# The last key block of a hybrid decoder layer, one own-token block later

## What was changed

The last key block (number 5) comes after own block 10, not 9. Own block 11 is then the only one between it and the mixing. The passing slots leave the ring at the first unit of own block 12 (unit 76), not of own block 13 (unit 80).

```diff
-KEYS_AFTER = {2: 2, 5: 3, 7: 4, 9: 5}
+KEYS_AFTER = {2: 2, 5: 3, 7: 4, 10: 5}
...
-            if key_of(step, numbers) == ("own", FIRST["abr"], 0):
+            if key_of(step, numbers) == ("own", FIRST["abr"] - 1, 0):
                 branches = u
```

## The computation

```python
h = rms_norm(x, norm_mix)
z = h @ w_in
aq, ak, av, mqk, mv, mo, mi, mf, ga, gm = split_cols(z)
att = diff_attention(aq, ak, av, lam, slopes)      # 8 heads, two maps of 64 each; softmax over all keys
att = rms_norm(att, attn_norm) * (1.0 - lam_init)
mqk = silu(causal_conv(mqk, conv_w, conv_b))
hm = mlstm(mq, mk, mv, mi + b_igate, mf + b_fgate) # 4 heads
hm = rms_norm(hm, mlstm_norm) * sigmoid(mo)
y = sigmoid(ga) * (att @ w_attn_br) + sigmoid(gm) * (hm @ w_mlstm_br)
x = x + y @ w_out
# cross-attention on 256 memory tokens (w_cq, w_ckv, w_co)
# squared-ReLU MLP (w_up, w_down), then rms_norm(x, norm_final)
```

## The kernel as it stood

| | |
|---|---|
| measured, 3 runs | 971.98, 973.13, 973.6 us (median 973.13) |
| span of the profiled execution, slowest core | 950.2 us (its own time is not listed apart; the three runs above are the times) |
| spans of cores 0, 1, 4 to 7 | 923.2 to 930.8 us, granted clock 0.981 to 0.986 |
| spans of cores 2 and 3 | 950.2 us, clock 0.953 and 0.949 |
| TensorE busy | 822.1 us (87%) |
| DMA queue of the stream | 278.94 MB, 86.7% of 16 engines |
| chain that ended last | PE 61%, DMA 31%, DVE 5% |

### Its profile

The page is one execution under the profiler, slowest core; times in us unless marked ns, Lnnn a source line. Parts: engine busy times, 40 slices in busy tenths (PEclk is TensorE's granted clock), DMA queues, the critical chain, the costliest instruction groups (busy, mean ns, idle before and its releaser), DMA issues.

```text
span 950.2 us, 9166 instructions; the slowest of 8 cores (923.2 to 950.2 us)
## 1 busy us (share of the span) xinstructions
PE 822.1 (87%) x3908; PEld 436.1 (46%) x3908; DVE 198.9 (21%) x352; ACT 159.1 (17%) x274; POOL 39.2 (4%) x20
## 2 busy tenths in 40 slices
PE   4499999999999999989999999999877766575765
PEld 3357574656657498844664445333222212121212
DVE  3954523313121322234110012001100000000001
ACT  5514311313131322222000112111000000000000
POOL 2800000000000000014000000000000000000000
PEclk9899999988888889989999999999999899999999
DMA  8925769978492999799999999999999999999993
GB/s 276 320 83 183 225 218 289 340 246 275 132 310 91 327 343 340 232 306 345 346 341 332 342 342 338 342 345 340 338 343 346 342 340 344 339 345 335 343 340 147
DMA packets 39927, 281.61 MB, mean 296 GB/s; under 512 B 4560, under 2 KB 5200, under 8 KB 5840
## 3 DMA queue, kind: packets, MB, share of 16 engines
q1 hardware_dynamic: 39600, 278.94, 86.7%
q10 hardware_dynamic: 288, 2.10, 0.7%
HBM read 280.50 MB, written 0.52 MB: 296 GB/s over the span
## 4 chain that ended last, share of the span: by engine, by line
PE 61%; DMA 31%; DVE 5%; issue 1%; ACT 1%; SPq 1%; POOL 0%; DVEq 0%; ACTq 0%; POOLq 0%
DMA ring<-w_stream 29%; PE acc L713 23%; PE key L774 4%; PE key L775 4%; PE key L776 4%; PE fold L727 4%; PE fold L871 3%; PE key L921 3%; PE key L937 3%; DMA x_raw<-x_all 2%; DVE xg_lo L1238 2%; PE acc L710 1%; PE aux L853 1%; PE aux L852 1%; PE aux L851 1%; PE aux L830 1%
## 5 line engine op out<-in xcount | busy, mean ns | idle before, releaser
L713 PE MATMUL acc<-ring,hid 128*64 128x512 f32 x512 | 127.8, 624 | 64.1 <-DMA ring<-w_stream 62.6
L713 PE MATMUL acc<-ring,normT 128*64 128x512 f32 x544 | 124.4, 598 | 19.2 <-DMA ring<-w_stream 19.0
L774 PE MATMUL key<-xg_hi,w_hi 128*128 128x512 f32 x192 | 83.1, 433 | 26.7 <-DVE ring_low L1311 26.7
L1060 ACT ACTIVATE part<-acc 128x512 f32<-128x512 f32 (+1 forms) x50 | 29.8, 597 | 452.5 <-PE acc L713 444.9
L713 PEld LDWEIGHTS acc<-ring,hid 128*64 128x64 f32 x512 | 33.0, 140 | 154.3 <-DMA ring<-w_stream 105.5
L713 PE MATMUL acc<-ring,h_ext 128*64 128x512 f32 x384 | 100.7, 663 | 0.0
L775 PE MATMUL key<-xg_lo,w_hi 128*128 128x512 f32 x192 | 80.9, 422 | 0.0
L776 PE MATMUL key<-xg_hi,ring_low 128*128 128x512 f32 x192 | 80.7, 420 | 0.0
L713 PEld LDWEIGHTS acc<-ring,normT 128*64 128x64 f32 x544 | 36.4, 136 | 93.5 <-issue 68.0
L727 PEld LDWEIGHTS fold<-fold_eye,part 128*128 128x128 f32 x392 | 48.9, 195 | 37.3 <-issue 37.3
L774 PEld LDWEIGHTS key<-xg_hi,w_hi 128*128 128x128 f32 x192 | 40.0, 208 | 39.1 <-DVE ring_low L1311 27.2
(11 more groups left out here) (214 smaller groups left out, 736.7 us busy)
## 6 DMA issues: line engine op xcount, KB each, us to landing
ring<-w_stream SPq DMA_DIRECT2D x256, 1024.0 KB, 19.9
x_raw<-x_all SPq DMA_DIRECT2D x4, 1024.0 KB, 15.8
x_nat<-x_rows SPq DMA_DIRECT2D x4, 1024.0 KB, 15.1
memg<-mem_all ACTq DMA_DIRECT2D x2, 1024.0 KB, 14.7
x_ext<-x_own SPq DMA_DIRECT2D x1, 608.0 KB, 16.2
out<-normT SPq DMA_DIRECT2D x2, 256.0 KB, 2.5
dist<-tables SPq DMA_DIRECT2D x1, 256.0 KB, 19.8
select<-tables SPq DMA_DIRECT2D x1, 256.0 KB, 16.9
```

The costliest lines, as they stand in the source:

```text
L713: ins = nc.tensor.matmul(bank[acc][half:half + TOK, :], src[:, k, :], w, start=k < 2, stop=k >= nk - 2)
L774: nc.tensor.matmul(bank[f"key{m}"][:], hi, xg_hi[:, k, :], start=k == 0, stop=False)
L1060: nc.scalar.activation(part[n % 2][0:rows, :], bank[acc][0:rows, :], ACT.Copy).then_inc(used[acc], 1)
```

## Timing with the edit

Faster: a run takes 1.4% less time than it did.

| | before | after |
|---|---|---|
| median | 972.56 us (971.77 to 973.6, 4 runs) | 959.84 us (959.5 to 960.19, 4 runs) |
| ratio | | 0.9859, 95% interval 0.9835 to 0.9883 |
| span of the profiled execution, slowest core | 950.2 us | 957.7 us (its own time was 959.5 us) |

The change takes 12.7 us off the time, where a longer time was forecast. The two spans go the other way: the profiled execution of after is 7.5 us longer than that of before. A time and a span differ by 1.8 us in the profiled run of after, but by 22 us in what was known of before: its profiled execution wasn't like its timed ones. Nearly all that follows comes from that gap.

What follows compares the result with a forecast made beforehand. TensorE bounds the kernel around the mixing, the weight stream from its end. From last key block to mixing, 17.6 us become about 22; TensorE loses 4 to 6 us, nearly all reaching the end: 978.5 us, range 974.8 to 982.5.

Steps and rivals of the forecast that it cites:

- The waits before the mixing: Between last key block and mixing, the first x_nat cuts hold up ScalarE and VectorE; TensorE loses 4 to 6 us.
- nearly all: At the kernel's end: nearly all of TensorE's loss arrives, as the stream had at most 5 us idle in 350 to 400 us.
- The counter-effect: Ring before the later last key block: if the stream alone sets the end, 3 us return, 970 us; faster 0.08.
- The passing slots: In the ring: their earlier leave costs the stream little, as the unit behind them waits for the mixing anyway.

Runs made afterwards that it cites:

- the second set: The changed kernel, unaltered, timed again in turns with the old order on another chip: 959.05, 959.09, 982.13 and 1021.84 us against 968.65 to 977.61 us.

## Review

### Why the prediction was wrong

The forecast was 978.5 us, slower; measured were 959.84 us against 972.56 us.

**The main cause of the measured gain is TensorE's granted clock, not work or waits saved.** With a weight stream of zeros, every core at a mean clock of 0.972 or more in every run, the sign turns: the old order (last key block after own block 9) took 934.06 us, the new order 940.17 us. With the real weights, cores run in part of the time at a granted clock of 0.81, in low stretches of 120 to 160 us. On a chip where the old order took what it took at first (968.65 to 977.61 us), each of its 7 runs had cores of 963.5 to 975.8 us, 36 of 56, 32 of them at a mean clock of 0.886 to 0.898; the changed kernel had such long cores in 2 of 8 runs (6 of 64 cores). The other cores were at a mean clock above 0.91, and at 947.0 to 952.2 us (mean 948.6) in the old order and, in the set beside it, 949.1 to 959.1 us (mean 954.2) in the new one. The sum closes: the long cores of the old order have a median of 968.95 us, some 20 us above its others. Taking away those 20 us and adding the 6 us of the order leaves a gain of 14 us, where 12.7 and, in the second set, 14.2 us were measured. That the 20 us are one more low stretch is read from the mean clocks; no trace caught a core of the old order in such a run.

What a low stretch costs is seen in one execution of the old kernel: two cores with the same program, one at 0.81 from 190 to 330 us, one at full clock, 950.2 against 926.4 us. The Trainium skill, "TensorE: Matmul & The Clock Gate", Part 1, tells of a limiter that holds a die at 13/16 of the clock when three or more of its cores run dense matmuls, and that all-zero operands don't trip it. The traces agree in the level (0.81), and the runs with zeros (the weights alone) had no low stretch. The same section of the Trainium skill says that the limit stays while the load lasts. Here it ended after 120 to 160 us (in one execution the clock was at 1.00 again from 190 to 300 us, with TensorE busy for 108 of the 110 us), and in some executions only one pair of cores of a die had it; the measurement decides.

**The waits before the mixing: right, and too small on the cores that set the time.** The step said that ScalarE and VectorE would wait for the rows of x ahead of the softmaxes, that TensorE would meet a used score bank, and that it would lose 4 to 6 us. All these waits came. With zeros at full clock, four cores of the new order waited 0.8 to 1.1 us for the bank, and their mixing started 4.7 us later than in the old order, as forecast. On the other four, the slowest, the bank took 3.5 to 4.0 us, and the mixing started 9.7 us later; beside these, 3.8 us were waits for the softmax weights and their split, against 1.6 us in the old order. Between the slowest cores of each order it was 9.1 us. Two terms were missed. First, TensorE's work was slower after the waits, as the granted clock fell in them to 0.50, the lower of its two levels (1.2 GHz): a group of eight small matmuls took 1.94 us instead of 1.10, and a mix matmul 0.52 us instead of 0.33. With that, 25.0 us passed from the key block to the mixing where 22 were forecast. Second, the time to compare with was read from a core at 0.81: without the own block it was 17.6 us there, and 15.9 us at full clock (23.4 less 7.5).

Removing the wait for x doesn't remove the cost. With its cuts moved behind the softmax weights, 4.0 us of waits stayed, and at full clock the kernel was still 4.1 and 5.3 us above the old order on two chips: one own block is too short for two softmaxes. How much of the 6 us the late landing of x makes up stays open, as the changed kernel itself wasn't run on those two chips.

**What reaches the end: less than "nearly all".** The measured cost of the order at one clock, 6.1 us, is near the 5.4 us of the forecast, but two misses offset each other in it, which is luck: the mixing was delayed more than forecast, and less of it reached the end. In the two executions with zeros, 7.3 of 9.7 us reached it on the four cores where x came late, and nothing of 4.7 us on the four where it came early (mean span 930.1 us in both orders). The counter-effect that the forecast named as its rival, 3 us from the stream's work being handed out earlier, fits this: the DMA share in 250 to 300 us was 0.85 against 0.75. It came beside the waits, not in their place; that it is what absorbed the 2 to 5 us wasn't tested.

**The passing slots: right.** The edit of the ring alone left every unit's slot as it was, with ratios of 0.9961 (0.9889 to 1.0033) and 0.9956 (0.9885 to 1.0027).

**The step that failed** is one that the prediction never took: it added its 5.4 us to 973.1 us as if both kernels would run at the same clock, and so put a difference of clock at nothing. The runs showed some 20 us in its place, against the old order. Its own figures spoke against it. The profiled span was 950.2 us, the times were 973 us, and in later runs a time is about 2 us above the longest core. So 20 us of the old time lay outside the profile that everything was read from.

**What stays open.** Why the old order has the additional low stretch in each run on that chip isn't settled. The two programs do the same work until the end of own block 9 (263 us at full clock), and no trace caught the old order in such a run. On two other chips low stretches come in part of the runs of either order, and neither adding waits to the old order nor taking them from the new one changed that in a way that can be read. That the order causes it is supported only by the counts (7 of 7 runs against 2 of 8, and the first 4 times of the old order at the same level). Why x landed in 7 us on some cores and in 10 us on others isn't known either.

### What to carry to other kernels

Compare the span of the profiled execution with the measured times before any sum: here a time was 2 us above its longest span, and where the two were 22 us apart, the profile had been taken at another clock than the times, a difference larger than the change. Two orders of such a kernel can be compared at one clock by feeding both zero weights: here that turned a gain of 12.7 us into a cost of 6.1 us, with a scatter of 3 us. And before moving the producer of a softmax nearer its consumer, add up the chain behind it, at full clock and on the slowest core: one own block of some 8 us didn't cover a chain of 21 us on some cores and 25 us on others.

### What was not expected of the hardware

- A low stretch lasted 120 to 160 us and took pairs of cores (0 and 1, 2 and 3, ...): in one execution of the old order cores 2 and 3 only, in the changed one all eight at 50 to 180 us.
- Such a stretch went with 20 to 24 us while TensorE was the limit, with 11 us at 420 to 570 us, and with 1 us or less at 540 to 740 us, where the stream was (DMA share 1.00).
- The old order had such stretches in each of 7 runs on one chip and on no core in 16 of 59 runs on two others, and took 940.16 to 1017.8 us there.
- Multiplying zeros instead of weights took 39 us off the old kernel's time (973.23 to 934.06 us), with the same instructions and transfers.
- The loads of x_nat landed 7.1 to 7.4 us after their issue on four cores and 9.9 to 10.4 us after it on the other four of one execution, and the spans differed with them (928.8 to 931.4 against 936.0 to 937.5 us).
